# GpSimd sums each tile's two accumulators in the last stage of a mixture-of-experts block

**Profile.** How to read it: one execution, slowest core, us unless ns; L and a number is a source line. 1 busy time by engine, 2 the same in 40 slices (tenths; PEclk the granted TensorE clock), 3 DMA queues, 4 the chain that set the end, 5 groups by cost and what they waited for, 6 DMA issues and landing times.

```text
span 2644.3 us, 50979 instructions
## 1 busy us (share of the span) xinstructions
PE 2598.9 (98%) x11816; PEld 2141.1 (81%) x11817; DVE 1771.2 (67%) x2561; ACT 1234.8 (47%) x1753; POOL 1321.0 (50%) x1090
## 2 busy tenths in 40 slices
PE   7999999999999999998999999999999999999998
PEld 6888888888888888876888888888888888888886
DVE  5544565556555555678777877777777767767758
ACT  3233332232333233326665665666666655656633
POOL 3000002220122002368887887778878777777753
PEclk9999999999999999998999999999999999999999
DMA  7223423442344334538988988889898878888888
GB/s 294 96 95 103 149 98 112 152 151 99 115 134 144 122 102 127 191 122 267 284 257 243 295 275 242 261 220 279 253 278 249 276 211 243 254 231 235 240 246 295
DMA packets 183231, 531.32 MB, mean 201 GB/s; under 512 B 37498, under 2 KB 55724, under 8 KB 183184
## 3 DMA queue, kind: packets, MB, share of 16 engines
q1 hardware_dynamic: 97664, 350.71, 36.7%
q0 software_dynamic: 65008, 162.14, 26.1%
q10 hardware_dynamic: 20512, 17.89, 2.2%
HBM read 435.34 MB, written 125.53 MB: 212 GB/s over the span
## 4 chain that ended last, share of the span: by engine, by line
PE 50%; DMA 2%; DVE 1%; issue 1%; DVEq 0%; POOL 0%; ACT 0%; ACTq 0%; POOLq 0%; SPq 0%; PEldq 0%
PE ps_gu L1896 11%; PE ps_gu L1894 11%; PE ps_gu L1895 11%; PE ps_y L1896 5%; PE ps_y L1895 5%; PE ps_y L1894 5%; PE ps_h L1950 1%; DMA expert_raw<-acc_odd 0%; DMA acc_odd<-outs_home,sidx 0%; DVE expert_lo L2118 0%; DMA out<-acc_tile 0%; DMA rows_home<-h_dram,gidx 0%; POOL rows_home L1819 0%; DVE expert_raw L2223 0%; DMA first_pad<-h_dram 0%
## 5 line engine op out<-in xcount | busy, mean ns | idle before, releaser
L1819 POOL DMA_INDIRECT rows_home<-h_dram,gidx x648 | 819.2, 1264 | 197.5 <-issue 196.6
L2118 DVE TENSOR_TENSOR expert_lo<-expert_raw,expert_hi 128x1024 f32 (+1 forms) x390 | 459.9, 1220 | 131.6 <-ACT expert_hi L1982 128.4
L1894 PE MATMUL ps_gu<-expert_hi,xl 128*128 (+1 forms) x1352 | 528.3, 391 | 11.7 <-DVE xl L2134 7.3
L1896 PE MATMUL ps_gu<-expert_hi,xh 128*128 (+1 forms) x1352 | 528.1, 391 | 0.0
L1895 PE MATMUL ps_gu<-expert_lo,xh 128*128 (+1 forms) x1352 | 527.6, 390 | 0.0
L1213 DVE TENSOR_TENSOR ul<-rows_home,uh 128x1024 fp32r<-128x1024 f32 x185 | 226.7, 1225 | 409.8 <-ACT uh L959 405.8
L131 POOL TENSOR_SCALAR rstd<-mean 128x1 f32<-128x1 f32 x29 | 7.4, 254 | 848.0 <-ACT junk L978 847.7
L1982 ACT ACTIVATE expert_hi<-expert_raw 128x1024 f32 (+1 forms) x390 | 391.5, 1053 | 36.5 <-issue 36.0
L662 PE MATMUL ps_t<-hh,ul 128*128 128x512 f32 x1024 | 401.9, 392 | 3.8 <-DVE hl L1451 3.8
L663 PE MATMUL ps_t<-hl,uh 128*128 128x512 f32 x1024 | 399.3, 390 | 0.0
L664 PE MATMUL ps_t<-hh,uh 128*128 128x512 f32 x1024 | 399.2, 390 | 0.0
(11 more groups left out here) (414 smaller groups left out, 3983.7 us busy)
## 6 DMA issues: line engine op xcount, KB each, us to landing
expert_raw<-experts SPq DMA_DIRECT2D x396, 512.0 KB, 5.8
rows_home<-units SPq DMA_DIRECT2D x190, 512.0 KB, 3.2
rows_home<-h_dram,gidx POOLq DMA_INDIRECT x656
h_dram<-outs_home ACTq DMA_DIRECT2D x17, 512.0 KB
acc<-x SPq DMA_DIRECT2D x4, 2048.0 KB, 8.6
expert_raw<-acc_odd SPq DMA_DIRECT2D x16, 512.0 KB, 8.0
expert_raw<-x POOLq DMA_DIRECT2D x14, 512.0 KB, 4.1
acc_odd<-outs_home POOLq DMA_DIRECT2D x13, 512.0 KB, 13.0
```

The source lines that it names most:

```text
L1819: nc.gpsimd.indirect_dma_start(xs[s][:, g * DQ:(g + 1) * DQ], None, h2_quarters, bass.IndirectOffsetOnAxis(ap=gidx[s][:, g:g + 1], axis=0) ...
L1894: nc.tensor.matmul(out_, sl, vh, start=first, stop=False)
L1896: return nc.tensor.matmul(out_, sh, vh, start=False, stop=last)
L2118: V.tensor_tensor(l_, raw[:, p, :], h_, ALU.subtract).then_inc(piece_ready, 1)
```

**Starting point.**

| what | value |
|---|---|
| median of 3 runs | 2645.34 us (2644.95 to 2646.46) |
| the profiled execution: its own time, and its span in the profile | 2646.03 us, 2644.3 us |
| TensorE busy over the span | 2598.9 us (98%) |
| VectorE, ScalarE, GpSimd busy over the span | 67%, 47%, 50% |
| in 2580 to 2600 us: TensorE, VectorE, ScalarE, GpSimd busy | 20.00, 19.14, 10.85, 8.05 us |
| in 2580 to 2600 us: DMA share, rate | 1.08, 326 GB/s |
| one VectorE sum of a tile (L2196), one scaling (L2223), one x_low (L2134), each by itself | 1.22, 1.28, 1.22 us |
| one root on GpSimd (L1863) when nothing holds it | 0.56 us |
| in 2620 to 2645 us: TensorE, VectorE busy; granted clock | 12.07, 16.90 us; 0.84 |

**Computes.**

```python
def reference(x, ...):                       # x: 1 x 2048 x 1024, float32
    ...                                      # pooling mixer, gated convolution, output projection
    h2 = rmsnorm(x, g_ffn).reshape(b * s, d)
    shared = swiglu(h2, s_gate, s_up, s_down)            # hidden 256
    routed = routed_experts(h2, w_router, router_bias, e_gate, e_up, e_down)   # 8 of 64 experts
    x = x + (shared + routed).reshape(b, s, d)
    return rmsnorm(x, g_final)               # y * rsqrt(mean(y*y) + eps) * g
```

**Patch.** The sums of the two accumulators move from VectorE to GpSimd. GpSimd sums the first four tiles ahead of its loop, and then, behind the stores of each shared tile's block, the block that comes three shared tiles later. VectorE waits for the sum's semaphore where it drained before. Two more tile homes, `xs[0]` and `xs[1]` (the gathered rows' buffers), make nine; both accumulators of a tile signal one semaphore. For the last tile, VectorE multiplies the tile by `gfin` while ScalarE squares it, and then scales the product by the root alone, into another buffer, from which it is stored.

```diff
@@ -65,7 +65,7 @@
 LINE = 16
 Q = 4
 DQ = D // Q
-TILES = 7
+TILES = 9
 ODDS = 4
 ROWS = S
 LISTS = NE + 2
@@ -1677,7 +1677,7 @@
         hth = [sb(f"hth{s}", [P, 2, P], F32R) for s in range(2)]
         htl = [sb(f"htl{s}", [P, 2, P], F32R) for s in range(2)]
         y = [hand.outs[:, s, :] for s in range(2)]
-        tile_acc = [raw[:, 0, :], raw[:, 1, :]] + [sb(f"acc_tile{k}", [P, D]) for k in range(3)] + [y[0], y[1]]
+        tile_acc = [raw[:, 0, :], raw[:, 1, :]] + [sb(f"acc_tile{k}", [P, D]) for k in range(3)] + [y[0], y[1], xs[0], xs[1]]
         tile_odd = [raw[:, 2 + k, :] for k in range(ODDS)]
         gfin = sb("gfin", [P, D])
         first_pad = sb("first_pad", [P, 2, 4])
@@ -1712,7 +1712,6 @@
         y_out = hand.y_out
         rows_in = [sem(f"rows_in{s}") for s in range(2)]
         tile_in = [sem(f"tile_in{k}") for k in range(TILES)]
-        odd_in = [sem(f"odd_in{k}") for k in range(ODDS)]
         z_summed = sem("z_summed")
         tile_out = [sem(f"tile_out{k}") for k in range(TILES)]
         last_out = sem("last_out")
@@ -1782,13 +1781,16 @@
                 k = t % TILES
                 if t >= TILES:
                     sp.wait_ge(tile_out[k], t // TILES * 16)
+                elif t == TILES - 2:
+                    sp.wait_ge(xs_turned, n * 2 + AHEAD)
+                    carry(sp, marks)
                 sp.dma_start(tile_acc[k][:, :], acc_tiles[0][FINAL[t][0]]).then_inc(tile_in[k], 16)
 
             def load_odd(t):
                 k = t % ODDS
                 if t >= ODDS:
                     sp.wait_ge(z_summed, t - ODDS + 1)
-                sp.dma_start(tile_odd[k][:, :], acc_tiles[1][FINAL[t][0]]).then_inc(odd_in[k], 16)
+                sp.dma_start(tile_odd[k][:, :], acc_tiles[1][FINAL[t][0]]).then_inc(tile_in[t % TILES], 16)
 
             for t in range(3):
                 load_even(t)
@@ -1805,8 +1807,7 @@
             for h in range(2):
                 half = slice(h * (D // 2), (h + 1) * (D // 2))
                 sp.wait_ge(z_normed, NT + h)
-                sp.dma_start(out_tiles[FINAL[NT - 1][0]][:, half], tile_acc[(NT - 1) % TILES][:, half]
-                             ).then_inc(last_out, 16)
+                sp.dma_start(out_tiles[FINAL[NT - 1][0]][:, half], xt[1][:, half]).then_inc(last_out, 16)
             sp.wait_ge(last_out, 48)
 
 
@@ -1869,10 +1870,18 @@
                 carry(pool, marks)
                 pool.dma_start(out_tiles[FINAL[t][0]], tile_acc[k][:, :]).then_inc(tile_out[k], 16)
 
+            def sum_tile(t):
+                k = t % TILES
+                pool.wait_ge(tile_in[k], (t // TILES + 1) * 32)
+                carry(pool, marks)
+                nc.gpsimd.tensor_tensor(tile_acc[k][:, :], tile_acc[k][:, :], tile_odd[t % ODDS], ALU.add
+                                        ).then_inc(z_summed, 1)
+
             pool.drain()
-            for t in range(NT - 2):
-                if FINAL[t][1] is None:
-                    continue
+            for t in range(POS[2] + 1):
+                sum_tile(t)
+            for u in range(NSH - 2):
+                t = POS[u]
                 tile_root(t)
                 plain = FINAL[t + 1][1] is None
                 if plain:
@@ -1880,6 +1889,9 @@
                 store(t)
                 if plain:
                     store(t + 1)
+                if u + 3 < NSH:
+                    for f in range(POS[u + 2] + 1, POS[u + 3] + 1):
+                        sum_tile(f)
             tile_root(NT - 2)
             tile_root(NT - 1)
             for k in range(TILES):
@@ -2188,18 +2200,10 @@
                     with dve.If(e > 0):
                         pieces_lo(e, 0, 3)
 
-            def sum_tile(t):
-
-                k = t % TILES
-                dve.wait_ge(tile_in[k], (t // TILES + 1) * 16)
-                dve.wait_ge(odd_in[t % ODDS], (t // ODDS + 1) * 16)
-                return V.tensor_tensor(tile_acc[k][:, :], tile_acc[k][:, :], tile_odd[t % ODDS], ALU.add
-                                       ).then_inc(z_summed, 1)
-
             def add_shared(t):
 
                 s, k = t % 2, POS[t] % TILES
-                dve.drain()
+                dve.wait_ge(z_summed, POS[t] + 1)
                 dve.wait_ge(down_done, n * 2 + (t + 2))
                 V.tensor_tensor(tile_acc[k][:, :], tile_acc[k][:, :], ps_y[s][:, :], ALU.add
                                 ).then_inc(z_added, 1)
@@ -2209,6 +2213,7 @@
                 t = NT - 1
                 half = slice(h * (D // 2), (h + 1) * (D // 2))
                 acc_half = tile_acc[t % TILES][:, half]
+                dve.wait_ge(z_summed, NT)
                 dve.wait_ge(down_done, n * 2 + (NSH + 1 + h))
                 V.tensor_tensor(acc_half, acc_half, ps_y[(NSH - 1) % 2][:, half], ALU.add).then_inc(z_added, 1)
 
@@ -2236,37 +2241,34 @@
                 hidden_low(n * 2 + (t - 1), (t - 1) % 2)
                 if t + 3 < AHEAD:
                     x_turn(n * 2 + (t + 3), (t + 3) % 2, n * 64 + ((t + 3) // 2 + 1) * 64)
-                if t > LATE:
-                    sum_tile(POS[t - 1])
-                if 2 <= t <= LATE:
-                    sum_tile(POS[t - 2])
                 if t >= 2:
                     add_shared(t - 2)
-                if t - 2 in PLAIN_AFTER:
-                    sum_tile(POS[t - 2] + 1)
                 if 3 <= t <= LATE:
                     scale(POS[t - 3])
                     if plain:
                         scale(POS[t - 3] + 1)
-                if t == LATE:
-                    sum_tile(POS[t - 1])
                 if LATE <= t < NSH - 1:
                     add_eps(POS[t - 2])
                     scale(POS[t - 2])
             hidden_low(n * 2 + (NSH - 1), (NSH - 1) % 2)
-            sum_tile(NT - 1)
             add_eps(NT - 3)
             add_shared(NSH - 2)
             scale(NT - 3)
             for h in range(2):
                 add_half(h)
             add_eps(NT - 2)
+            dve.drain()
+            V.tensor_tensor(xt[0][:, :], tile_acc[(NT - 1) % TILES][:, :], gfin[:, :], ALU.mult
+)
+            dve.drain()
             dve.wait_ge(z_mean, NT + 1)
             V.tensor_scalar(mean[:, 1:2], mean[:, 1:2], mean[:, 2:3], EPS, ALU.add, ALU.add
                             ).then_inc(z_eps, 1)
             scale(NT - 2)
+            dve.wait_ge(z_rstd, NT)
             for h in range(2):
-                scale(NT - 1, slice(h * (D // 2), (h + 1) * (D // 2)))
+                half = slice(h * (D // 2), (h + 1) * (D // 2))
+                V.tensor_scalar(xt[1][:, half], xt[0][:, half], rstd[:, 1:2], None, ALU.mult).then_inc(z_normed, 1)
 
 
 def lay_out(x, g_mix, w_in, b_gate, w_pool_group, pool_scale, w_pool_out, conv_w, w_conv_out, w_o,
```

**Estimate beforehand.** The last stage was taken as a relay bound by GpSimd's sums in line with VectorE's x_low and scalings: 6.3 plus 2.5, less 1.2 and some 0.4, net about 7 to 8 us later; forecast 2653 us, range 2642 to 2661.

**Outcome.** New time over old: 1.0044, so close to no change.

The changed kernel took 2658.72 us (median of 9 runs) beside 2646.46 us for the kernel before on the same chips: 1.0044 times as long, 95% interval 1.0031 to 1.0056, so 8 to 15 us more. The forecast was 2653 us in 2642 to 2661, slower.

The account below looks back on a forecast made before the run.

Parts of the forecast that it names:

- Direction and exclusion: Last stage: kernel slower, chance 0.60; GpSimd's sums and VectorE's x_low and scalings exclude each other and run one after another.
- A stage with two sums and two roots takes 10.5 us: Last stage, one stage's last scaling to the next's: 10.5 us against 8.41; three such stages add 6.3 us.
- x_low goes first and holds the sum up by 0.95 us: Last stage, after the store and its wait: VectorE's x_low holds the port another 0.95 us before GpSimd's two sums.
- The stage that scales three tiles, +2.5 us: Last stage, where three tiles are scaled: a sum falls between GpSimd's stores and its last root, another 2.5 us.
- The single-tile stage, -1.2: Last stage, the stage with a single tile: gives back 1.2 us.
- The last tile gives back 0.4 us: End of the last stage: scaling the last tile by one scalar gives back some 0.4 us.
- The extra homes change nothing on this chain: Last stage: the extra tile homes change nothing on the chain of store, x_low, sums, roots and scalings.

**Why the prediction was right, and where it was not.**

The main cause: GpSimd's sums of 2.4 us and VectorE's operations with two operands in SBUF do not run at the same time. So taking 16 sums off VectorE put 18.4 us of holding into its six x_low (the subtraction `xt - xh` of the shared rows), and TensorE, which needs what follows x_low in VectorE's order, waited 14.5 us where it had waited 5.1. The last stage, from the first load of an odd accumulator tile to the end, grew from 85.9 to 97.3 us. With only x_low's second operand moved to PSUM (a bank of zeros, so that the low part was left out), GpSimd's work unchanged, it fell to 88.0 us. With the roots ahead of the sums it took 96.0, and 83.3 when in that order x_low and the scalings took their second operand from PSUM (there the product with `gfin` was left out too).

**Direction and exclusion: right.** The forecast read from the kernel's first 20 us that a scaling which met a GpSimd operation took 3.30 us in place of 1.28, and made of it that the sums line up with VectorE's work. The Trainium skill, page "SBUF — State Buffer", section "SBUF: two separate sides", says that a VectorE operation with two inputs in SBUF and a GpSimd one that reads SBUF hold a shared pair of ports exclusively, each for its whole instruction. The traces agree: x_low lasted 2.7 to 6.2 us beside sums and 1.2 with one operand in PSUM.

**A stage with two sums and two roots takes 10.5 us: right in size, by luck in its parts.** Measured from one `hid`, the product that makes the hidden rows, to the next: 9.89, 10.60 and 10.30. From the end of one pair of scalings to the end of the next (2605.03 to 2615.88) the trace has 10.85 us: 1.15 of store and its wait, 4.74 of sums, 1.10 of x_low, 1.39 of htl (the low part of the turned hidden rows) and the addition of the shared expert's output, 2.47 of scalings. The forecast had x_low at 0.95 ahead of the sums and two roots of 0.56 on this path; the roots were over at 2612.96, before the scalings began at 2613.41. The x_low behind the sums and the addition, which the forecast left out, took their place. Nor did the next `hid` wait for the scalings: it came 1.26, 1.00 and 0.48 us after them, behind ScalarE's squares, which wait for the addition.

The price was set against 8.41 in all three, and in the third the kernel before had taken 10.22, after VectorE had waited 1.73 us for a load:

```profile
2606.50 1.23 DVE L2196 TENSOR_TENSOR acc_tile<-acc_tile,expert_raw 128x1024 f32<-128x1024 f32 x1 [1.73 <-DMA expert_raw<-acc_odd]
```

So beside that trace the three cost 3.8 us and not 6.3. The wait is not in every trace: with the sums on VectorE, seven homes and only the last tile's handling and the semaphore changed, the stage took 8.40 us, and beside that kernel the three cost 5.6.

**x_low goes first and holds the sum up by 0.95 us: wrong.** It was the other way round: x_low was held, mostly through both sums, and so delayed the addition, the squares and the next `hid`. In the stage with two sums and a single tile to scale, for which the forecast had no term, x_low took 6.23 us and the stage 12.04 against 7.75: 4.3 us. With x_low's operand in PSUM that stage took 9.95. This is the step that failed, and with the next one it is why the forecast of 7 to 8 us met only two thirds of the loss. That the time still came within 6 us of the forecast owes something to luck: 4.3 and 2.8 us had no term, and the three stages had 2.5 us too much.

**No term for the start: missed.** From the first load of an odd tile to the first `hid` that waits for it, the kernel before took 9.5 us and the changed one 12.3. Of these 2.8 us, 1.1 come after the first sum has begun: a sum on GpSimd takes 2.40 us where VectorE took 1.22, and the next `hid` stands behind two of them. The other 1.7 come before it: the first sum began 5.46 us after the load's issue and not 3.74. In all five traces with GpSimd's sums this took 4.3 to 5.5 us, in the three with VectorE's 3.7 to 4.0; why stays open.

**The stage that scales three tiles, +2.5 us: right,** measured 13.31 - 10.42 = 2.9. **The single-tile stage, -1.2: right,** if the one behind it is meant, 5.76 - 7.09 = -1.3.

**The last tile gives back 0.4 us: wrong.** Its two half scalings fell from 1.41 to 0.88 us, but the multiplication ahead delays the epsilon by 0.35, so that the last scaling ends only 0.2 us sooner after the additions of halves (5.5 us in place of 5.7). Then the last stores take longer, 3.2 us to the end of the span in place of 2.6, and 3.0 or more in every trace with this scaling; why is not shown. From the first addition of halves to the end it was 8.2 us before and 8.7 after. From the last `hid` to that addition, though, 8.5 us became 7.0, as no sums stand on VectorE there any more.

Sum, in the order of time: start 2.8, first stage 0.1 (7.46 - 7.39), the stage of 12.04 4.3, the three 3.8, the one of three tiles 2.9, the next -1.3, the way from the last hidden to the last addition -1.5, the rest 0.4: 11.5 us, beside 11.4 from the spans.

**The extra homes change nothing on this chain: right for the change,** where seven homes gave 99.0 us of last stage and nine 97.3. With the sums on VectorE nine homes did cost: 88.5 against 84.4 us, 3.2 of it in the stage where loads of transposed rows came 3.1 us late.

What stays open: why x_low lost to both sums, once though it had started in the record 0.38 us before the first, while a scaling got in between two of them. With seven homes an x_low got in between as well (2.70 us, the second sum 3.20), where GpSimd stood 0.15 us waiting for a load. The stage lengths come from one trace each; the times bear out the order (1.0044 for the change, 1.0013 with x_low reading PSUM, intervals that do not touch).

**What to carry to other kernels.**

Before work goes from VectorE to GpSimd, list the VectorE operations that will run beside it and read two operands in SBUF: here two sums of 2.4 us made a subtraction of 1.22 us last up to 6.23, and the work moved came back as waiting. Price such a move by the chain of the stage, in which both durations added here, and ask of every stage, the first and the odd ones too, which of the two is held. With one operand in PSUM the two engines did run side by side here; the kernels that showed it left values out, so they price the holding and are not a finished remedy.

**What the runs showed of the hardware.**

- A VectorE instruction that has been held by one GpSimd operation can be held through the next as well: x_low of 6.23 us beside sums of 2.41 and 2.39. With the roots ahead of the sums a scaling got in between, and the second sum grew from 2.38 to 3.38 us.
- The holding acts on tiny operations too: a pair of roots of 128 values took 1.08 us where x_low read PSUM, and 2.08 where x_low with two operands in SBUF ran beside them.
- One operand in PSUM was enough: x_low, the additions and the scalings kept 1.20 to 1.28 us while GpSimd summed.
- Two more homes for loads delayed another engine's transfer: the transposed rows came 3.1 us late with nine homes and not with seven, the sums on VectorE in both.
